# Conformer convolution over eight shifts with two tokens to a column, and mixers B and A alternating in the first unit

### What does this kernel compute?

```python
h = einsum("btd,de->bte", x, w_in)                 # 1024 -> 4608
# mixer A: y_a = a_bg * conv3(a_cg * a_v) * silu(a_z)
# mixer B:
u_b = b_v * sigmoid(b_g)
u_b = causal_depthwise_conv(u_b, conv_b_w, conv_b_b)   # 31 taps, 512 channels
u_b = silu(layer_norm(u_b, ln_b_g, ln_b_b))
y_b = u_b * silu(b_z)
# mixer C: trailing means over 2, 4, 8, 16 positions minus the token, a 128x128 map per group, times silu(c_z)
out = einsum("bte,ed->btd", concatenate([y_a, y_b, y_c]), w_out)   # 1536 -> 1024
x = layer_norm(ALPHA * x + out, ln_g, ln_b)
```

### Which lines change?

The projections of mixer B read the tokens in pairs, so that even and odd tokens land in two planes of the bank. The gated values go to `UB` in planes as well. Two new DMAs per tile (`spread`) rewrite 64 channels times 2 planes as 128 partitions of a new buffer `V`; eight DMAs (`copied`, four before, each of half the columns) copy 16 channels times 2 planes at 4 shifts of a pair, so 128 partitions are 16 channels at 8 shifts. A matmul's 32 outputs are 16 channels at 2 tokens. There are still 32 matmuls for a tile, each with half the columns. ScalarE evicts each tile in two halves to a new buffer `CP`, and two more DMAs (`moved`) take these back to `CB` with a channel per partition. The norm and the gates run on planes, and GpSimd's last product writes tokens in order. Tap matrices, bias and mask are laid out to match (the mask and the taps are now bf16).

In the first unit the groups are now taken as B0, A0, B1, A1, B2, A2, B3, A3, with the weights loaded in that order.

```diff
+        CP = [b16(59472 + 1024 * i, 512) for i in range(4)]
+        V = [b16(65616 + 1088 * i, 544) for i in range(2)]
+        def planes(ap, n):
+            return ap[:, 0:2 * n].rearrange("p (b m) -> p b m", b=2)
+        def pairs(ap):
+            return ap.rearrange("p (m b) -> p b m", b=2)
-        def quads(U, w):
-            return U[:, 0:4 * w].rearrange("p (s c) -> p s c", s=4)
+        def eighths(U, w):
+            return U[:, 0:8 * w].rearrange("p (s c) -> p s c", s=8)
+        def project_pairs(pe, bank, slot, tok, n, k0, k1):
+            for k in range(k0, k1):
+                ins = pe.matmul(planes(bank, n // 2), lhsT=wrg_t[:, slot, k, :], rhs=pairs(xt(k, tok, n)), start=(k == 0), stop=(k == 7))
+            return ins
         def conv(pe, bank, q, U, d, n, i0, i1):
             for i in range(i0, i1):
-                j, s4 = i // 4, i % 4
-                ins = pe.matmul(bank[32 * s4:32 * s4 + 32, 0:n], lhsT=Lm_t[:, q, s4, j, :], rhs=U[:, s4, d + 4 * j:d + 4 * j + n],
-                                start=(j == 0), stop=(j == 7), tile_position=(0, 32 * s4))
+                r, j, c = i // 16, i // 4 % 4, i % 4
+                ins = pe.matmul(bank[32 * c:32 * c + 32, r * n:r * n + n], lhsT=Lm_t[:, q, 4 * r + c, j, :],
+                                rhs=U[:, 4 * r + c, d + 4 * j:d + 4 * j + n], start=(j == 0), stop=(j == 3), tile_position=(0, 32 * c))
# TensorE, the second tile: 192 columns for 384 tokens
-            conv(pe, PS[6], 0, quads(U3[1], 412), 0, 384, 3, 32).then_inc(pe_conv, 1)
+            conv(pe, PS[6], 0, eighths(U3[1], 204), 0, 192, 0, 16)
+            pe.wait_ge(copied[3], 64)
+            conv(pe, PS[6], 0, eighths(U3[1], 204), 0, 192, 16, 32).then_inc(pe_conv, 1)
# SyncE, one tile (before: four copies and nothing else)
+            sp.dma_start(out=V[0][:, 0:176], in_=UB[0][0:64, 0:352]).then_inc(spread[0], 16)
+            sp.dma_start(out=V[0][:, 176:352], in_=UB[0][64:128, 0:352]).then_inc(spread[1], 16)
+            sp.wait_ge(spread[0], 16)
+            sp.dma_start(out=eighths(U3[0], 172)[:, 0, :], in_=shifted(V[0], 0, 0, 172)).then_inc(copied[0], 16)
...
+            sp.dma_start(out=eighths(U3[0], 172)[:, 7, :], in_=shifted(V[0], 176, 3, 172)).then_inc(copied[1], 16)
...
+            sp.wait_ge(act_conv_out, 1)
+            sp.dma_start(out=planes(CB[0][0:64, 32:320], 144), in_=CP[0][:, 0:144]).then_inc(moved[0], 16)
+            sp.wait_ge(act_conv_out, 2)
+            sp.dma_start(out=planes(CB[0][64:128, 32:320], 144), in_=CP[0][:, 144:288]).then_inc(moved[0], 16)
```

More of the change, by code:

```diff
@@ L145, in build_nc @@
         RES_X = [xT_t[:, 2048 * i:2048 * i + 2048].bitcast(F32) for i in range(3)]
+        TB = [tB_t[:, g, :].rearrange("p (b m) -> p b m", b=2) for g in range(4)]
         TC = [tC_t[:, g, :] for g in range(4)]
@@ new lines, in tensor_program @@
+            pe.wait_ge(act_head, 1)
+            project(pe, PS[4], 2, 704, 384, 0, 8).then_inc(pe_proj, 1)
+            pe.wait_ge(act_head, 2)
+            pe.wait_ge(w_in_landed[3], 64)
+            project(pe, PS[2], 3, 16, 304, 0, 8).then_inc(pe_proj, 1)
+            pe.wait_ge(act_conv_out, 24)
+            pe.wait_ge(w_in_landed[4], 64)
+            project(pe, PS[5], 4, 32, 288, 0, 8).then_inc(pe_proj, 1)
+            pe.wait_ge(act_square, 3)
+            pe.matmul(PS[6][:, 0:288], lhsT=ones_t[:], rhs=SQ[0][:, 0:288], start=False, stop=False).then_inc(pe_squares_sum, 1)
@@ new lines, in tensor_program @@
+            pe.wait_ge(act_square, 4)
+            pe.matmul(PS[6][:, 0:288], lhsT=ones_t[:], rhs=SQ[1][:, 0:288], start=False, stop=True).then_inc(pe_squares_sum, 1)
+            pe.wait_ge(dve_c_pooled, 2)
+            pe.matmul(PS[7][:, 0:384], lhsT=pw_t[:, 0, 3, :], rhs=DPL[1][:, 0:384], start=True, stop=True).then_inc(pe_pool_map, 1)
+            project(pe, PS[1], 3, 320, 384, 0, 8).then_inc(pe_proj, 1)
+            pe.wait_ge(act_c_mapped, 1)
+            project(pe, PS[3], 4, 320, 384, 0, 8).then_inc(pe_proj, 1)
@@ new lines, in tensor_program @@
+            pe.wait_ge(dve_c_pooled, 4)
+            pe.matmul(PS[6][:, 0:288], lhsT=pw_t[:, 0, 2, :], rhs=DPL[1][:, 0:288], start=True, stop=True).then_inc(pe_pool_map, 1)
+            pe.wait_ge(act_c_mapped, 2)
+            project(pe, PS[7], 4, 704, 384, 0, 8).then_inc(pe_proj, 1)
+            pe.wait_ge(act_head, 4)
+            pe.wait_ge(w_in_landed[5], 64)
+            project(pe, PS[1], 5, 16, 304, 0, 8).then_inc(pe_proj, 1)
+            pe.wait_ge(act_c_gate, 2)
+            pe.wait_ge(w_in_landed[6], 64)
@@ new lines, in tensor_program @@
+            project(pe, PS[3], 6, 32, 288, 0, 8)
+            pe.wait_ge(act_tail, 2)
+            project(pe, PS[0], 5, 320, 384, 0, 8).then_inc(pe_proj, 1)
+            pe.wait_ge(act_mean_square, 1)
+            pe.wait_ge(dve_c_pooled, 5)
+            pe.matmul(PS[4][:, 0:384], lhsT=pw_t[:, 0, 2, :], rhs=DPL[0][:, 0:384], start=True, stop=True).then_inc(pe_pool_map, 1)
+            pe.wait_ge(act_c_mapped, 3)
+            project(pe, PS[5], 6, 320, 384, 0, 8)
+            pe.matmul(PS[2][:, 0:384], lhsT=ones_t[:], rhs=SQ[0][:, 0:384], start=False, stop=False).then_inc(pe_squares_sum, 1)
@@ new lines, in tensor_program @@
+            pe.matmul(PS[2][:, 0:384], lhsT=ones_t[:], rhs=SQ[1][:, 0:384], start=False, stop=True).then_inc(pe_squares_sum, 1)
+            pe.wait_ge(act_c_mapped, 4)
+            project(pe, PS[6], 5, 704, 384, 0, 8).then_inc(pe_proj, 1)
+            pe.wait_ge(act_head, 5)
+            pe.wait_ge(dve_c_pooled, 6)
+            pe.matmul(PS[1][:, 0:384], lhsT=pw_t[:, 0, 2, :], rhs=DPL[1][:, 0:384], start=True, stop=True).then_inc(pe_pool_map, 1)
+            pe.wait_ge(dve_variance, 2)
+            project(pe, PS[2], 6, 704, 384, 0, 8).then_inc(pe_proj, 1)
@@ new lines, in tensor_program @@
+            pe.wait_ge(act_square, 7)
+            pe.matmul(PS[0][:, 0:512], lhsT=ones_t[:], rhs=SQ[0][:, 0:512], start=True, stop=False).then_inc(pe_squares_sum, 1)
+            pe.wait_ge(act_square, 8)
+            pe.matmul(PS[0][:, 0:512], lhsT=ones_t[:], rhs=SQ[1][:, 0:512], start=False, stop=False).then_inc(pe_squares_sum, 1)
+            pe.wait_ge(copied[6], 320)
+            conv(pe, PS[3], 1, eighths(U2[1], 268), 0, 256, 0, 16)
+            pe.wait_ge(copied[7], 320)
+            conv(pe, PS[3], 1, eighths(U2[1], 268), 0, 256, 16, 32).then_inc(pe_conv, 1)
@@ new lines, in tensor_program @@
+            pe.wait_ge(copied[5], 512)
+            conv(pe, PS[1], 1, eighths(U3[2], 204), 0, 192, 16, 32).then_inc(pe_conv, 1)
+            pe.wait_ge(act_a_value, 25)
+            pe.wait_ge(copied[6], 512)
+            conv(pe, PS[4], 1, eighths(U3[3], 204), 0, 192, 0, 16)
+            pe.wait_ge(copied[7], 512)
+            conv(pe, PS[4], 1, eighths(U3[3], 204), 0, 192, 16, 32).then_inc(pe_conv, 1)
+            pe.wait_ge(act_square, 17)
+            pe.matmul(PS[3][:, 0:256], lhsT=ones_t[:], rhs=SQ[0][:, 0:256], start=False, stop=False)
@@ new lines, in tensor_program @@
+            pe.wait_ge(moved[3], 224)
+            pe.matmul(PS[3][:, 0:384], lhsT=ones_t[:], rhs=CB[2][:, 320:704], start=False, stop=False)
+            pe.wait_ge(moved[2], 256)
+            pe.matmul(PS[3][:, 0:384], lhsT=ones_t[:], rhs=CB[3][:, 320:704], start=False, stop=True).then_inc(pe_sum, 1)
+            pe.wait_ge(act_square, 19)
+            pe.matmul(PS[4][:, 0:384], lhsT=ones_t[:], rhs=SQ[0][:, 0:384], start=True, stop=False).then_inc(pe_squares_sum, 1)
+            pe.wait_ge(act_square, 20)
@@ L1454, in tensor_program @@
-            pe.wait_ge(act_square, 31)
+            project(pe, PS[5], 5, 64, 256, 0, 8).then_inc(pe_proj, 1)
+            pe.wait_ge(act_a_gate, 26)
+            project(pe, PS[0], 2, 320, 384, 0, 8).then_inc(pe_proj, 1)
+            pe.wait_ge(act_a_value, 27)
+            project(pe, PS[1], 3, 320, 384, 0, 8).then_inc(pe_proj, 1)
+            pe.wait_ge(act_square, 21)
+            pe.matmul(PS[4][:, 0:384], lhsT=ones_t[:], rhs=SQ[0][:, 0:384], start=False, stop=False).then_inc(pe_squares_sum, 1)
@@ new lines, in tensor_program @@
+            pe.wait_ge(act_square, 22)
+            pe.matmul(PS[4][:, 0:384], lhsT=ones_t[:], rhs=SQ[1][:, 0:384], start=False, stop=True).then_inc(pe_squares_sum, 1)
+            pe.wait_ge(dve_a_gates, 26)
+            project(pe, PS[7], 4, 320, 384, 0, 8).then_inc(pe_proj, 1)
+            project(pe, PS[3], 5, 320, 384, 0, 8).then_inc(pe_proj, 1)
+            pe.wait_ge(dve_a_product, 27)
+            project(pe, PS[6], 2, 704, 384, 0, 8).then_inc(pe_proj, 1)
+            pe.wait_ge(act_a_gate, 27)
@@ new lines, in tensor_program @@
+            pe.matmul(PS[0][:, 0:384], lhsT=ones_t[:], rhs=SQ[0][:, 0:384], start=True, stop=False).then_inc(pe_squares_sum, 1)
+            pe.wait_ge(act_square, 24)
+            pe.matmul(PS[0][:, 0:384], lhsT=ones_t[:], rhs=SQ[1][:, 0:384], start=False, stop=False).then_inc(pe_squares_sum, 1)
+            pe.wait_ge(dve_a_gates, 27)
```

(126 more changed lines are left out.)

7051 lines of the change are left out of this document (3643 added, 3408 removed).

### What does the profiler show before the change?

The page is one execution under the profiler, slowest core; times in us unless marked ns, Lnnn a source line. Parts: engine busy times, 40 slices in busy tenths (PEclk is TensorE's granted clock), DMA queues, the critical chain, the costliest instruction groups (busy, mean ns, idle before and its releaser), DMA issues.

```text
span 783.4 us, 15388 instructions; the slowest of 8 cores (782.3 to 783.4 us)
## 1 busy us (share of the span) xinstructions
PE 767.5 (98%) x5269; PEld 411.2 (52%) x5269; DVE 488.2 (62%) x769; ACT 381.7 (49%) x631; POOL 305.9 (39%) x383
## 2 busy tenths in 40 slices
PE   8899999999999999999999999999999999999994
PEld 7566666654444444445555566666444444444441
DVE  0422369967646678556564666975755657976367
ACT  1222467565445675254554577546343457535421
POOL 5120159673110147347111026956400114862393
PEclk9999999999999999999999999999999999999998
DMA  8997799977888765654897896995656667460022
GB/s 124 169 166 153 173 171 159 166 115 175 180 207 210 172 122 69 93 69 78 177 203 163 174 218 105 153 169 73 136 137 177 164 161 181 66 93 2 0 97 119
DMA packets 76603, 108.51 MB, mean 139 GB/s; under 512 B 24112, under 2 KB 45536, under 8 KB 76016
## 3 DMA queue, kind: packets, MB, share of 16 engines
q0 software_dynamic: 29072, 61.33, 47.4%
q1 hardware_dynamic: 47456, 46.20, 22.7%
HBM read 116.78 MB, written 16.78 MB: 170 GB/s over the span
## 4 chain that ended last, share of the span: by engine, by line
PE 92%; DMA 3%; POOL 2%; issue 1%; DVE 1%; ACT 0%; DVEq 0%; POOLq 0%; ACTq 0%
PE ps L259 61%; PE ps L276 21%; PE ps L266 7%; DMA xT<-xint 3%; POOL mem L4988 0%; POOL mem L5004 0%; POOL yb L4998 0%; DVE Rb L3504 0%; DVE xT L4797 0%; DVE xT L4802 0%; DVE xT L4805 0%; POOL wrg L4810 0%; DVE stt L4793 0%; DVE xT L4791 0%; DVE xT L4783 0%
## 5 line engine op out<-in xcount | busy, mean ns | idle before, releaser
L259 PE MATMUL ps<-xT,wrg 128*128 128x512 bf16 (+6 forms) x2880 | 528.9, 339 | 2.8 <-DMA xT<-xint 1.8
L259 PEld LDWEIGHTS ps<-xT,wrg 128*128 128x128 bf16 x2880 | 279.5, 98 | 233.0 <-issue 11.2
L276 PE MATMUL ps<-wo,yb 128*128 128x512 bf16 x768 | 178.8, 379 | 0.1
L276 PEld LDWEIGHTS ps<-wo,yb 128*128 128x128 bf16 x768 | 75.0, 98 | 86.4 <-issue 0.7
L266 PE MATMUL ps<-mem,Lm 128*32 128x384 bf16 (+3 forms) x1280 | 59.9, 339 | 0.0
L266 PEld LDWEIGHTS ps<-mem,Lm 128*32 128x32 bf16 x1280 | 32.2, 97 | 27.0 <-issue 8.5
L290 DVE TENSOR_TENSOR Lm<-dmask_s,w4s 128x1024 bf16<-128x1024 f32 x16 | 20.6, 1290 | 36.8 <-DMA w4s<-w 21.9
L253 PE MATMUL ps<-yb 128*128 128x128 bf16 x171 | 12.4, 241 | 1.9 <-DVE yb L3105 1.9
L253 PEld LDWEIGHTS ps<-yb 128*128 128x128 bf16 x171 | 11.9, 110 | 2.1 <-issue 1.8
L4830 POOL TENSOR_TENSOR yb<-mem 128x288 bf16<-128x288 f32 x1 | 0.8, 787 | 20.0 <-DVE mem L3131 20.0
L1979 ACT ACTIVATE mem<-ps 128x320 f32<-128x320 f32 x1 | 0.4, 439 | 12.2 <-PE ps L259 12.2
(11 more groups left out here) (1998 smaller groups left out, 1248.5 us busy)
## 6 DMA issues: line engine op xcount, KB each, us to landing
wrg<-w_in_r POOLq DMA_DIRECT2D x144, 256.0 KB, 5.9
mem<-mem SPq DMA_DIRECT2D x64, 135.0 KB, 4.1
Rb<-xin SPq DMA_DIRECT2D x16, 512.0 KB, 5.7
x1s<-Rb POOLq DMA_DIRECT2D x16, 512.0 KB, 4.4
Rb<-x1s SPq DMA_DIRECT2D x13, 512.0 KB, 5.4
mem<-mem SPq DMA_DIRECT2D x64, 103.0 KB, 5.1
wo<-w_out_r POOLq DMA_DIRECT2D x24, 256.0 KB, 9.5
out<-Rb POOLq DMA_DIRECT2D x8, 512.0 KB, 3.5
```

The lines of the kernel that those rows point to most:

```text
L259: ins = pe.matmul(bank[:, 0:n], lhsT=wrg_t[:, slot, k, :], rhs=xt(k, tok, n), start=(k == 0), stop=(k == 7))
L276: ins = pe.matmul(bank[:, :], lhsT=yb_t[:, c, off:off + 128], rhs=wo_t[:, c, 512 * h:512 * h + 512], start=(i == 0), stop=(i == 11))
```

### How long did it take before?

| | before |
|---|---|
| median of 3 runs | 786.21 us |
| profiled execution, its own time | 785.11 us |
| its span on the slowest core | 783.4 us |
| granted TensorE clock, 8 cores | 0.995 to 0.996 |
| TensorE busy | 767.5 us (98%) |
| VectorE, ScalarE, GpSimd busy | 488.2, 381.7, 305.9 us |
| packets of the SyncE queue | 47,456 (22.7% of the DMA engines' time) |
| packets of the GpSimd queue | 29,072 (47.4%) |

### What happened to the run time?

New time over old: 1.104, so slower.

The changed kernel took 868.39 us (median of 4 runs, 866.79 to 874.06) where the kernel before took 786.41 us (median of 4, 785.15 to 787.32): a ratio of 1.104, with an interval of 1.098 to 1.110. It is 82 us slower.

What follows compares the result with a forecast made beforehand. TensorE was taken to bound the kernel: 786.2 us less 24.4 us of convolution plus 4 us of new waits gave 765.8 us, predicted as 766 us with a range of 759 to 779.

Steps and rivals of the forecast that it cites:

- TensorE bounds the kernel, and what leaves its queue comes off the end unless it turns into a wait: Whole kernel: TensorE is 92% of the chain of waits and busy 98% of the span, so work removed shortens the run.
- The convolution falls from 61.3 to 36.9 us: Mixer B's convolution on TensorE: the same 1,280 matmuls with half the columns, 24.4 us saved.
- the 25 ns of a weight load: Two smallest convolution shapes: matmuls estimated at 22 and 21 ns were held at 25 ns, 6.4 us in all.
- Projections that read every second token cost what they cost now: Mixer B's projections on TensorE: reading every second token was taken to add no time.
- Alternating B and A about covers the longer chain in the first unit, and 4 us of new waits are enough: First unit: A's four projections between B's tiles about cover the added DMA latency; 4 us of new waits allowed.
- twelve issues, 8.3 us a tile: SyncE's queue: twelve DMAs a tile instead of four, at 0.69 us of issue each.
- In the other units a tile has 15 us or more around it, and the chain fits: Units after the first: some 15 us or more of TensorE work around each B tile hides the DMA chain.
- The strongest way to a slower kernel: First unit: SyncE's queue falls behind, TensorE waits 2.5 us for each of 12 tiles, about 792 us; chance of slower 0.08.

### Why was the prediction wrong?

The main cause of the 82 us: a tile of the convolution now needs twelve DMAs, issued one after the other by SyncE, with two landings in series between them, and this takes longer than TensorE's work between two tiles. TensorE waits, and right after the waits its clock is at the lower level. With the transfers ahead of the convolution left out the kernel took 772.8 us on cores 4 to 7 (median), with them 861.1 us in the profiled execution; on core 6 of each, 848.8 less 775.6 is 73 us, of which 53 us are idle time (79.5 against 26.7) and 20 us are busy time, nearly all of it at a lower clock (769.3 against 748.9).

- **TensorE bounds the kernel, and what leaves its queue comes off the end unless it turns into a wait.** Right as a rule; it turned into a wait.
- **The convolution falls from 61.3 to 36.9 us.** Right and slightly cautious. On core 6 of the run with the spreads left out, so with one transfer ahead of the matmuls instead of two, the four shapes took 15.8, 13.5, 2.7 and 2.5 us, 34.5 together. The smallest went below the 25 ns of a weight load that the prediction took as a floor: 2.5 us / 128 is 20 ns. In the changed kernel itself it is 41.1 us on the slowest core, at a clock of 0.925.
- **Projections that read every second token cost what they cost now.** A small miss, about 7 us by the run without transfers ahead of the convolution. In the changed kernel at full clock, eight plain matmuls of 512 columns (L298) take 1.72 us from start to start, and eight that read in pairs (L280) 1.81 us (226 ns each against 215):

```profile
645.03 2.10 PE L298 MATMUL ps<-wo,yb 128*128 128x512 bf16 x9
646.97 1.97 PE L280 MATMUL ps<-xT,wrg 128*128 128x512 bf16 x8
648.78 1.89 PE L298 MATMUL ps<-wo,yb 128*128 128x512 bf16 x8
650.50 1.97 PE L280 MATMUL ps<-xT,wrg 128*128 128x512 bf16 x8
```

  The page "SBUF — State Buffer" of the Trainium skill says in its note on cachelines that bf16 reads may step by up to 8 elements at no cost; a step of 2 costs about 5% here, and the measurement decides.
- **Alternating B and A about covers the longer chain in the first unit, and 4 us of new waits are enough.** This is the step that failed. The prediction counted twelve issues, 8.3 us a tile, and never set them, with the landings that SyncE sits through, against the time that a tile has. Without the transfers ahead of the convolution, two tiles come at a time, and the starts in the first unit (core 4) are:

```profile
53.23 1.34 PE L290 MATMUL ps<-feed,Lm 128*32 128x144 bf16 x64
61.20 1.34 PE L290 MATMUL ps<-feed,Lm 128*32 128x192 bf16 x64
76.30 1.50 PE L290 MATMUL ps<-feed,Lm 128*32 128x192 bf16 x64
96.37 1.34 PE L290 MATMUL ps<-feed,Lm 128*32 128x144 bf16 x64
122.05 1.34 PE L290 MATMUL ps<-feed,Lm 128*32 128x192 bf16 x64
131.94 1.50 PE L290 MATMUL ps<-feed,Lm 128*32 128x192 bf16 x64
```

  From the first to the last are 78.7 us for ten tiles, 7.9 us a tile, and never more than 12.8 us. The twelve issues alone take about 7.5 us (0.62 us each). Next to nothing is left for a spread to land, which took 7.76 us in one tile of the changed kernel and 4.1 to 4.5 us at the median of its larger tiles on core 6, and for the copies to release its buffer. On the slowest core the waits before the convolution were 53.5 us in all units, not 4; TensorE was idle for 35.2 us up to 200 us, where it was idle for 3.4 us before.
- **In the other units a tile has 15 us or more around it, and the chain fits.** This failed too. In the trace of the kernel before, the third unit starts its ten tiles from 378.77 to 463.18 us, 8.4 us a tile, and the second has 11.5 us a tile (80.7 us from its first to its eighth); 13 to 15 us stand only around its first tiles, two every 26 to 30 us:

```profile
378.77 2.36 PE L266 MATMUL ps<-mem,Lm 128*32 128x256 bf16 x64
463.18 2.79 PE L266 MATMUL ps<-mem,Lm 128*32 128x384 bf16 x64
```

  In the changed kernel TensorE was idle for 16.2 us from 200 to 340 us and for 6.2 us from 390 to 490 us. There SyncE's fixed order also holds residual loads, transposes and the two transfers behind each convolution, which wait for ScalarE's evictions.
- **No term for the clock.** The prediction took 0.995 for granted. The clock of the eight cores fell to 0.925 to 0.961. On core 6 that goes with 20 us of extra busy time. On the slowest core the extra is some 47 us (796.9 against about 750), and of these about 30 us belong to its 160 us at 0.81 (160 times 0.19, an estimate), whose cause is open.
- **The strongest way to a slower kernel** was named rightly: SyncE's in-order queue falls behind. It was given 30 us and the first unit only, and a chance of 0.08. The queue's own arithmetic, 8.3 us of issues by the prediction's price and a landing of 4 to 5 us (the medians of the old copies) against 8.4 us a tile in the third unit, was in reach of the trace of before, and would have made it a likely case.

Shown by runs: that the transfers ahead of the convolution are the cause; that the order of the groups is not (788.7 us with the old convolution in the new order); that the number of DMAs counts for much more than their packets (790.2 us with four copies of full size, 843.4 us with eight of half size, medians of cores 4 to 7). Not settled: how the cost divides between the issues, the landing that SyncE waits for, and the release of the two spread buffers; and what holds the clock at 0.81 on some cores. Leaving out four copies a tile recovers most of the loss (790.2 us), and so does leaving out the spreads (802.4 us). That either does it because it brings the sum for a tile down to about TensorE's pace is the reading that fits both; no run measures the sum itself. Moving four of the twelve issues to ScalarE recovered nothing (870.2 us): ScalarE gave them late, and SyncE waited up to 17.7 us for them.

### What carries over to other kernels?

Before a rearrangement that halves an engine's work but doubles the DMAs that feed it, add up what the issuing queue does for one tile, issues and every landing that it waits for in order, and set the sum against the time between two tiles on the bounding engine; if it doesn't fit, the bounding engine's savings turn into waits. Price a wait of several us on TensorE higher than its length: here each us of idle time brought another 0.4 us of slower matmuls (20 us to 53 us on core 6, which had no long stretch at 0.81). Moving DMAs to another engine's queue helps only if that engine gives them early in its own order.

### What did the runs show of the hardware?

After a wait of several us the granted clock was at 0.50 and back at 1.00 within about 4 us (466 to 470 us on core 1); behind two waits of 4.8 and 1.9 us at 64 to 71 us on core 6 it took until about 78 us. Apart from that, it can stay at a mean of 0.81 for some 160 us with TensorE busy nearly all the time, on two neighbouring cores at once and not on others of the same execution: from 500 to 550 us core 1 had 0.81 and core 2 had 0.97. The same level came on core 0 of the run with the old convolution in the new order (486 to 500 us), with no wait ahead of it, so the waits are not needed for it. A stretch like this cost less than it looks: core 1, at 0.81, was busy for 49.2 of these 50 us and core 2 for 42.0, and core 1's span was 9 us longer (872.5 against 863.2). That slower matmuls give late operands time to land is the likely reason, not shown by a run.

Four column groups of 128 to 144 columns run at 20 to 21 ns a matmul (2.5 and 2.7 us for 128), below the 25 ns that the weight loads of the kernel before had seemed to cost. There a load took 97 ns on average and 1,280 of them 32.2 us together, so the loads overlap: 25 ns is a share of their common busy time, and no floor.
